# When the output-weight chunks of a decoder layer are requested, and into which buffers

## What was changed

Chunk c of `w_out` now lies in the place of halo buffer 3 - c, and during head 6 each chunk is requested once that buffer's last projection group has been issued, each request waiting for the chunk before it to land. The requests of chunks 1 to 3 at the start of head 7, with their reads of `Vt16` and `xc0_0`, are gone. The first residual columns come in two loads of four row tiles, the first at the start of head 6 into ring 0, the second at the start of head 7 into ring 1. In `wo_mm`, the transposes of row tile t - 2 are issued after the second of the three column blocks rather than after the first.

```diff
-        woc = [A(f"woc{c}", [128, 16, 512], BF16, 16 * c * K) for c in range(4)]
+        woc = [A(f"woc{c}", [128, 16, 512], BF16, 16 * (3 - c) * K) for c in range(4)]
...
+        def load_xc0(t0, ringname):
+            S.alias([ringname], [f"xc0_{t}" for t in range(t0, t0 + 4)])
+            S.dma("sp", plain_dma(xc0[:, t0:t0 + 4, :], d_xo.ap().rearrange("(t p) c -> p t c", p=128)[:, t0:t0 + 4, 0:512]),
+                  f"s_xc0_{t0}", writes=[f"xc0_{t}" for t in range(t0, t0 + 4)])
+
...
             else:
-                S.alias(["ring0", "ring1"], [f"xc0_{t}" for t in range(8)])
-                S.dma("sp", plain_dma(xc0[:, :, :], d_xo.ap().rearrange("(t p) c -> p t c", p=128)[:, :, 0:512]), "s_xc0",
-                      writes=[f"xc0_{t}" for t in range(8)])
+                load_xc0(4, "ring1")
...
                 stream = Stream([wo0_group(t) for t in range(8)])
+            if h == 6:
+                load_xc0(0, "ring0")
             n = len(units)
             for i, (pS, pPV) in enumerate(units):
                 pS()
                 if h > 0 and i == 1:
                     head_norm(h - 1)
-                if h == 7 and i == 1:
-                    for c in range(1, 4):
-                        load_wo(c, ["Vt16", "xc0_0"])
...
                 stream.emit(q)
-                if h == 6 and not wo_on and stream.left() <= 64:
-                    wo_on.append(1)
-                    S.alias([f"xTh{j}" for j in range(4)], [f"wo{c}" for c in range(4)])
-                    load_wo(0)
+                while h == 6 and len(wo_on) < min(4, stream.i):
+                    c = len(wo_on)
+                    S.alias([f"xTh{3 - c}"], [f"wo{c}"])
+                    load_wo(c, [f"wo{c - 1}"] if c else [])
+                    wo_on.append(c)
...
             run_mms(gs[0], 16)
+            if t >= 1:
+                ln1_B(t - 1)
+            run_mms(gs[1], 16)
             if t >= 2:
                 tr1_tile(t - 2)
-            if t >= 1:
-                ln1_B(t - 1)
-            for g in gs[1:]:
-                run_mms(g, 16)
+            run_mms(gs[2], 16)
```

## The program it belongs to

```python
hcat = x @ w_in[l]                                  # 2048 -> 4608 columns
...
o_dil = dilated_mixture_attn(heads(q_d), heads(k_d), heads(v_d), rel_bias)
...
mix = jnp.concatenate([o_dil, o_sg, o_mem], axis=-1) @ w_out[l]   # (B,S,2048)
x = layer_norm(DEEPNORM_ALPHA * x + mix, ln1_g[l], ln1_b[l])
f = (jax.nn.silu(x @ w_gate[l]) * (x @ w_up[l])) @ w_down[l]
x = layer_norm(DEEPNORM_ALPHA * x + f, ln2_g[l], ln2_b[l])
```

## Where the time went without the edit

| | |
|---|---|
| time, median of 3 | 1760.68 us (1760.31 to 1762.61) |
| span of the profiled execution | 1781.3 us (core 3) |
| spans and mean TensorE clock of cores 2 and 3 | 1779.1 and 1781.3 us, 0.956 and 0.952 |
| spans and mean TensorE clock of the other six | 1749.3 to 1757.2 us, 0.969 to 0.971 |
| TensorE busy | 1654.3 us (93%) |
| VectorE, ScalarE busy | 498.6 us (28%), 270.5 us (15%) |
| 595 to 636 us (most of head 6): DMA share | 0.55 |

### One profiled run, no edit

One profiled execution on the slowest core, in us unless ns is written; L12 is line 12 of the kernel. 1 busy time (PEld: TensorE's weight loads), 2 busy tenths in 40 slices (PEclk: granted clock), 3 DMA queues, 4 the chain that ended last, 5 costly groups with the idle time before them and its releaser, 6 DMA issues.

```text
span 1781.3 us, 27064 instructions; the slowest of 8 cores (1749.3 to 1781.3 us)
## 1 busy us (share of the span) xinstructions
PE 1654.3 (93%) x10774; PEld 1018.6 (57%) x10774; DVE 498.6 (28%) x820; ACT 270.5 (15%) x467; POOL 95.1 (5%) x135
## 2 busy tenths in 40 slices
PE   6899999999999953998999999999999999999992
PEld 2578887555555531444444444444444478888882
DVE  0053110046555532787101010010101011111148
ACT  0210001144444410234000000000000000000000
POOL 2100000000000000000001001000000000100000
PEclk9878889999999975999999999999999999999996
DMA  9995859323443296544447749544445354456624
GB/s 149 161 171 95 139 85 123 87 46 65 83 91 75 50 188 106 122 157 158 73 78 106 119 71 137 83 82 71 71 79 84 51 166 66 66 81 87 91 100 142
DMA packets 154977, 180.59 MB, mean 101 GB/s; under 512 B 54591, under 2 KB 105279, under 8 KB 154344
## 3 DMA queue, kind: packets, MB, share of 16 engines
q0 software_dynamic: 63152, 114.30, 41.6%
q1 hardware_dynamic: 88620, 59.85, 12.4%
q10 hardware_dynamic: 3084, 4.72, 1.9%
HBM read 270.03 MB, written 27.82 MB: 167 GB/s over the span
## 4 chain that ended last, share of the span: by engine, by line
PE 81%; DVE 7%; DMA 7%; issue 2%; POOL 1%; ACT 1%; SPq 1%; DVEq 0%; ACTq 0%; POOLq 0%
PE psf L335 75%; DMA ring<-winsg 3%; DMA woc<-wout 2%; DMA trilf<-tril 1%; DVE Y L346 1%; PE psf L843 1%; DVE Y L351 1%; DVE xr L935 1%; DVE xr L346 1%; DMA xc<-xo 1%; DVE stats_c L937 1%; PE psf L671 1%; PE psf L670 1%; SPq L291 1%; DVE xr L351 0%
## 5 line engine op out<-in xcount | busy, mean ns | idle before, releaser
L335 PE MATMUL psf<-x1T,gu 128*128 128x512 bf16 x2816 | 610.0, 380 | 0.0
L335 PEld LDWEIGHTS psf<-x1T,gu 128*128 128x128 bf16 x2816 | 276.0, 98 | 333.2 <-issue 2.5
L1016 DVE TENSOR_TENSOR hTa<-psf,sgt 128x512 bf16<-128x512 f32 x64 | 44.3, 692 | 394.6 <-PE psf L335 391.5
L335 PE MATMUL psf<-xTo,ring 128*128 128x512 bf16 x640 | 152.8, 379 | 0.0
L1013 ACT ACTIVATE sgt<-psf 128x512 f32<-128x512 f32 x88 | 52.6, 598 | 544.2 <-PE psf L335 544.2
L335 PE MATMUL psf<-xTh,ring 128*128 128x512 bf16 x512 | 126.9, 379 | 0.0
L335 PE MATMUL psf<-ring,xTh 128*128 128x256 bf16 x1024 | 123.8, 289 | 0.0
L335 PE MATMUL psf<-wdA,hTa 128*128 128x256 bf16 x1024 | 117.0, 273 | 0.0
L335 PE MATMUL psf<-wdB,hTa 128*128 128x256 bf16 x1024 | 117.0, 273 | 0.0
L335 PEld LDWEIGHTS psf<-ring,xTh 128*128 128x128 bf16 x1024 | 105.7, 103 | 17.5
L335 PE MATMUL psf<-ring,xTo 128*128 128x256 bf16 x768 | 103.5, 307 | 5.8 <-DMA ring<-winsg 2.9
(11 more groups left out here) (144 smaller groups left out, 1344.9 us busy)
## 6 DMA issues: line engine op xcount, KB each, us to landing
gu<-wgu POOLq DMA_DIRECT2D x44, 1024.0 KB, 9.5
wdA<-wd POOLq DMA_DIRECT2D x16, 704.0 KB, 16.9
wdB<-wd POOLq DMA_DIRECT2D x16, 704.0 KB, 17.0
xTh<-xTh POOLq DMA_DIRECT2D x8, 1024.0 KB, 40.3
ring<-winqk POOLq DMA_DIRECT2D x8, 1024.0 KB, 12.8
woc<-wout POOLq DMA_DIRECT2D x8, 1024.0 KB, 19.8
Y<-x1d SPq DMA_DIRECT2D x8, 1024.0 KB, 13.4
vd<-vst SPq DMA_DIRECT2D x96, 64.0 KB, 8.2
```

What stands on the lines that cost most here:

```text
L335: return [(lambda e, ps, k=k: e.matmul(ps, lhsT=lhs(k), rhs=rhs(k), start=(k == 0), stop=(k == n - 1))) for k in range(n)]
L1016: S.op("dve", lambda e: e.tensor_tensor(out=hT_ap(f_, slice(tb * 512, (tb + 1) * 512)), in0=ps, in1=sgt[tb][:, :], op=ALU.mult), reads=[bn ...
```

## Forecast, written ahead of the run

The prediction took head 7 to be bound by a wait, not by work: the first output-projection eviction waiting for weight chunks 1 to 3. Sum: 1760.7 - 48.8 + 3 - 5 = 1709.9, say 1710 us, range 1700 to 1726.

## On the chip

The edit saved 2.7% of the run time.

| | before | after |
|---|---|---|
| time, median | 1761.05 us (1760.31 to 1762.61) | 1711.58 us (1711.15 to 1717.99) |
| ratio, 95% interval | | 0.9728, 0.9712 to 0.9744 |
| span of the profiled execution | 1781.3 us (core 3) | 1709.5 us (core 3) |
| spans of the other cores | 1749.3 to 1779.1 us | 1699.2 to 1707.6 us |
| TensorE busy | 93% | 95% |

The change takes 49.5 us off.

The account below looks back on a forecast made before the run.

Parts of the forecast that it names:

- that wait goes, 48.8 us on the path: Heads 6 and 7: with "xc0_0" out of the chunk requests, the first output-projection eviction stops waiting for chunks; saves 48.8 us.
- long been there: First output-projection eviction in head 7: claimed the residual had landed long before, leaving chunks 1 to 3 as the wait.
- give back 3 us to shared DMA engines: Head 7: value loads and residuals share the DMA engines with chunks 2 and 3; costs 3 us.
- 5 us from later transposes: Tile stage after head 7: transposes one group later find most inputs ready, cutting TensorE idle time; saves 5 us.
- The strongest counter-case: Head 7: chunks beside small-packet value loads delay its values and land after 727; about 1765 us, no chance given.

## Looking back

### Why the forecast was right, and which of its steps were not

The forecast was 1710 us (1700 to 1726); the kernel took 1711.58 us. Direction, size and the main mechanism were right; two small terms and one attribution were not, and part of the closeness was luck.

**Main cause: a false reader.** In the kernel before, the requests of weight chunks 1 to 3 named the residual buffer `xc0_0` among their reads, though they do not use its data. The scheduler took them for readers, so they went out only when the residual had landed, and the first output-projection eviction, which rewrites that buffer, waited until all three chunks were in: VectorE 54.10 us, TensorE behind it 48.35 us. With that name taken out and nothing else changed, the kernel took 1727.4 us, about 33 us less than before. With it put back into the changed kernel, all else kept, it took 1745.21 us, 33.6 us more.

**The step "that wait goes, 48.8 us on the path" was right in its sum and wrong in its cause.** The stretch of heads 6 and 7 shrank from 126.6 to 76.4 us, 50.2 us. The forecast put all of this down to the false reader and took the residual to have "long been there". But removing the false reader alone gives about 33 us. Behind that wait stood two true ones, which had ended sooner:
- the 2 MB residual load itself. The trace before had a row that shows it: the load was requested at 642.21 us and took 11.94 us, while VectorE was idle from 642.05 us on. With the false reader gone, TensorE lost 10.1 us to it; with the chunks requested early and the residual still in one load, the eviction waited 36.23 us and the kernel took 1739.0 us, 27.4 us above the changed one. Loading half of it a head earlier removes this.
- the chunks' landing at tile 0. With the false reader gone and the residual in halves, but the chunks still requested in head 7, TensorE waited 15.9 us for chunks 2 and 3 and the kernel took 1727.96 us. Requesting them from head 6 on, as the halo buffers come free, removes this.

So the parts do not add up singly: early requests with the residual in one load are slower (1739.0 us) than late requests with one load (1727.4 us), two half loads with late requests give nothing measurable (1727.96 us), and half loads and early requests together give 1711.58 us. That the whole 48.8 us came out is partly luck: the forecast did not see that the last 16 us hang on the half loads and the early requests together, and chunk 3 landed less than 1 us before it was wanted.

On this the Trainium skill, DMA: Bandwidth & Descriptors, section Rules for kernel authors, advises to issue a DMA early, compute, and wait late. The 16 us between late and early requests agree. The same section says that DMAs spread over SP, ACT and GpSimd all run on the same 16 DMA engines and interleave. The traces agree, and it limits the first rule here: the 2 MB residual load on SyncE's queue landed in 11.9 us in the kernel before, where the chunks were requested after it, and in 23.2 us beside early chunks on GpSimd's queue, with the residual still in one load.

**The step "give back 3 us to shared DMA engines" did not happen, if only just.** The forecast put the end of the transfers at about 680 us on the time axis of before and tile 0's call for chunk 3 at about 685. Events stand 21.0 us later on that axis than on the one of after (head 7's first output-projection matmul at 637.51 us there, at 616.50 here), so these are 659 and 664 us; measured were 661.7 and 662.6 us, and no wait for the chunk shows (0.2 us on core 0). Head 7's value loads did get slower, the median of its five 128 KB pieces 14.4 us against 8.7 before, but TensorE waited for none of them: its list of waits holds no transfer, and the longest wait on the way to the value products was 0.7 us.

**The step "5 us from later transposes" failed.** It took TensorE's idle time at the transposes for time that a later place would save. TensorE waited there 10.4 us before and 10.5 us after, and the stage from the first tile to the SwiGLU block took 103.1 us before and 103.0 us after. The old order put back into the changed kernel took 1710.43 us. The pace of this stage is VectorE's. Both engines look full in its middle (TensorE busy for 26.75 of 28 us, VectorE for 25.45), but from 692 to 756 us VectorE waited for nothing, at 12.3 us a tile, while TensorE waited 0.7 us for it in each tile. The later transposes only moved TensorE's waits from inside the tiles to the last one. These are the last lines of that wait in the kernel before (start, duration, TensorE's instruction, idle time before it), and then after:

```profile
816.16 1.05 PE L986 MATMUL psf<-identb,xb 128*128 128x128 bf16 x16 [0.70 <-ACT xb L970]
...
828.50 1.86 PE L986 MATMUL psf<-identb,xb 128*128 128x128 bf16 x16 [4.38 <-ACT xb L970]
```
```profile
744.83 1.05 PE L989 MATMUL psf<-identb,xb 128*128 128x128 bf16 x16 [0.71 <-ACT xb L973]
...
757.06 1.87 PE L989 MATMUL psf<-identb,xb 128*128 128x128 bf16 x16 [7.73 <-ACT xb L973]
```

The two wrong terms, +3 and -5 us, both measured nothing and nearly cancelled; without them the sum would have been 1711.9 us.

**The strongest counter-case**, chunks that hold up head 7's values and land too late, so that the wait only changes its name, did not come about in the changed kernel. A milder form did when the residual was put back into one load: beside the chunks the value loads took 14.13 us to issue, the residual load stood behind these in SyncE's queue, and the eviction waited for it. That took 1739.0 us and not 1765, and the forecast had not singled the residual load out.

What is open: how the 16 us divide between the early requests and the new places, that is, whether the new places of the chunks (chunk c where halo buffer 3 - c was) matter apart from making the early requests possible; the two were not tried apart from each other.

### What to carry to other kernels

An ordering wish written as a read makes a writer wait for a transfer that has nothing to do with it; where an engine waits for a DMA whose data it does not use, look for such a reader first. Behind a long wait look for the next ones before pricing its removal: take every other transfer that the stage needs, with its landing time, and see when it would be wanted once the long wait is gone. Idle time of one engine is no saving where another engine sets the pace of the stage.

### What the runs showed of the hardware

The time that SyncE's queue takes to issue a load depends on what else is in flight. The same three value loads of head 7 took 4.35 us to issue with the false reader alone taken out, where GpSimd's queue had no chunk under way beside them; they took 7.25 us in the changed kernel and 14.13 us in the changed kernel with the residual in one load, both with a chunk under way. Loads queued behind them start that much later. With the slower landing (23.2 against 14.4 us) this put the 2 MB residual load 20 us later, 656.68 against 636.28 us at the eviction that waits for it.

The kernel before shows the same without any chunk. Around the starts of heads 1 to 5 GpSimd requested a 1 MB weight load within 0.2 us of this group of value loads, and their issue took 8.95 to 10.44 us; at the starts of heads 6 and 7 there was no such request, and it took 2.81 and 3.23 us. For heads 5, 6 and 7:

```profile
559.34 0.74 POOL L288 DMA_DIRECT2D ring<-winqk  x1 [38.10 <-PE psf L778]
```
```profile
559.24 10.44 SPq L291 DMA_DIRECT2D Vt<-vd  x3
...
598.16 2.81 SPq L291 DMA_DIRECT2D Vt<-vd  x3
...
637.05 3.23 SPq L291 DMA_DIRECT2D Vt<-vd  x3
```
